# One PSUM bank per use in the expert layers, and the gathering products moved ahead of the up product

## What was changed

Each use gets banks of its own: bank 4 for gate products; bank 5 for up products, turned hidden values and places (with the slots' weights now in the same bank, columns 256 and up, and under the same signal); 6 and 7 for down products. Gathered chunks and conditioning products take 6, 7 and 4 in turn (`pool_bank`). In the stream of each of the three engines the conditioning product and the gathering move from behind the up product to between scatter and up product.

```
+                GATE_BANK, UP_BANK, DOWN_BANKS, POOL = 4, 5, (6, 7), (6, 7, 4)
+                pool_turn = [0]
+                def pool_bank():
+                    pool_turn[0] += 1
+                    return POOL[pool_turn[0] % 3]
                 def gather(g, ks):
                     for k in ks:
-                        b = next_bank(*key, "in", g, k)
+                        b = bank(pool_bank(), *key, "in", g, k)
-                def slot_weights(g):
-                    b = next_bank(*key, "weight", g)
...
+                def places(u, g=None):
+                    b = bank(UP_BANK, *key, "place", u)
                     pe.wait_ge(vector.sem, vector.at(*key, "ranks"))
                     for t in range(TT):
                         last = mm(banks[b][:, t * P:(t + 1) * P], MO.place[:, t, r:r + 1].broadcast_to([P, P]), ident,
                                   True, True)
+                    if g is not None:
+                        pe.wait_ge(vector.sem, vector.at(*key, "comb"))
+                        for i, (r, at, n, _) in enumerate(GROUPS[g]):
+                            for t in range(TT):
+                                last = mm(banks[b][0:64 * n, T + i:T + i + 1],
...
                     last.then_inc(sums.sem, sums.up(*key, "place", u))
                 def up(name, u):
-                    b = next_bank(*key, name, u)
+                    b = bank(GATE_BANK if name == "gate" else UP_BANK, *key, name, u)
                 def turn(u):
-                    b = next_bank(*key, "turned", u)
+                    b = bank(UP_BANK, *key, "turned", u)
                 def down(u):
-                    bs = [next_bank(*key, "out", u, h) for h in range(2)]
+                    bs = [bank(DOWN_BANKS[h], *key, "out", u, h) for h in range(2)]
@@ PE, the loop over u
                     if u >= 1:
                         scatter(u - 1)
+                    if layer == 0 and 0 <= u < 12:
+                        ada_more(b=pool_bank())
+                    g, ks, last_turn = gather_turns(u)
+                    gather(g, ks)
                     if u + 1 < NU:
                         up("up", u + 1)
-                    g, ks, last_turn = gather_turns(u)
-                    gather(g, ks)
                     if u >= 0:
                         down(u)
-                    if last_turn:
-                        slot_weights(g)
-                    if u + 1 < NU:
-                        places(u + 1)
-                    if layer == 0 and 0 <= u < 12:
-                        ada_more()
+                    if 0 <= u < NU - 1:
+                        places(u + 1, g if last_turn else None)
@@ ACT and DVE, the loop over u: the same move
+                    if layer == 0 and 0 <= u < 12:
+                        ada_more()
+                    if g is not None:
+                        gather(g, ks)
                     if u + 1 < NU:
...
-                    if g is not None:
-                        gather(g, ks)
```

## The computation

```
idx, wts = route(x2, w_router, b_router)             # two experts per token, and their weights
xs = x2[buf_tok].reshape(n_blocks, MOE_ROW_BLOCK, D)  # tokens gathered by expert
def expert_block(args):
    xb, e = args
    return (silu(xb @ w_gate[e]) * (xb @ w_up[e])) @ w_down[e]
ys = lax.map(expert_block, (xs, block_expert)).reshape(cap, D)
y = zeros((T, D)).at[buf_tok].add(ys * buf_w[:, None])    # scattered back with the weights
```

## Baseline

| | |
|---|---|
| median of three runs | 3540.01 us |
| profiled execution | 3539.4 us, its span 3537.6 us |
| PE busy | 2988.3 us, 84% of the span |
| DVE busy | 2192.4 us, 62% |
| ACT busy | 1529.6 us, 43% |
| mean granted clock of TensorE | 0.915 of full speed |
| first expert layer's loop | 488 to 973 us of the span |
| second expert layer's loop | 1276 to 1742 us |

### One profiled run, no edit

How to read it: one execution, slowest core, us unless ns; L and a number is a source line. 1 busy time by engine, 2 the same in 40 slices (tenths; PEclk the granted TensorE clock), 3 DMA queues, 4 the chain that set the end, 5 groups by cost and what they waited for, 6 DMA issues and landing times.

```text
span 3537.6 us, 41378 instructions
## 1 busy us (share of the span) xinstructions
PE 2988.3 (84%) x16192; PEld 2506.6 (71%) x16192; DVE 2192.4 (62%) x3324; ACT 1529.6 (43%) x2153; POOL 133.8 (4%) x175
## 2 busy tenths in 40 slices
PE   7888979988867778888679998899936778997998
PEld 6666667777656666776568987778923368996897
DVE  2233077777763477878755764547679944776576
ACT  0111035656622256666535555545520024553454
POOL 1000000000000000000000000000015400000000
PEclk9899989999988889999889998999967889998999
DMA  8444457887742257778543553244511143554353
GB/s 272 146 140 131 143 191 262 294 288 274 273 155 96 83 214 263 276 245 285 192 156 129 191 185 107 96 131 167 193 59 33 59 140 108 185 181 141 120 191 108
DMA packets 373491, 610.31 MB, mean 173 GB/s; under 512 B 9616, under 2 KB 232864, under 8 KB 373168
## 3 DMA queue, kind: packets, MB, share of 16 engines
q1 hardware_dynamic: 367328, 585.14, 48.6%
q0 software_dynamic: 5968, 22.53, 1.8%
HBM read 606.58 MB, written 1.05 MB: 172 GB/s over the span
## 4 chain that ended last, share of the span: by engine, by line
PE 70%; DVE 18%; issue 5%; ACT 5%; DMA 2%; POOL 0%; DVEq 0%; ACTq 0%; SPq 0%; POOLq 0%
PE bank L575 15%; PE bank L572 15%; PE bank L573 15%; PE bank L574 15%; DVE ARENA L1983 5%; PE bank L643 5%; DVE parts L1970 3%; DVE ARENA_R L1995 2%; ACT parts L1434 2%; DVE ARENA L1995 1%; PE bank L580 1%; ACT ARENA L1442 1%; PE bank L891 1%; PE bank L957 1%; PE bank L854 1%
## 5 line engine op out<-in xcount | busy, mean ns | idle before, releaser
L1970 DVE TENSOR_TENSOR parts<-ring,parts 128x1024 fp32r<-128x1024 f32 x896 | 1051.1, 1219 | 313.2 <-ACT parts L1434 312.3
L1434 ACT CAST parts<-ring 128x1024 fp32r<-128x1024 f32 x896 | 890.8, 1045 | 245.8 <-PE bank L574 191.9
L572 PE MATMUL bank<-ARENA_R,parts 128*128 128x256 f32 x2112 | 600.2, 284 | 49.0 <-DVE ARENA_R L1995 24.2
L574 PE MATMUL bank<-ARENA_R,parts 128*128 128x256 f32 x2112 | 597.8, 283 | 0.0
L573 PE MATMUL bank<-ARENA_R,parts 128*128 128x256 f32 x2112 | 597.7, 283 | 0.0
L572 PE MATMUL bank<-parts,ARENA_R 128*128 128x512 f32 x1184 | 488.1, 412 | 66.5 <-issue 30.0
L573 PE MATMUL bank<-parts,ARENA_R 128*128 128x512 f32 x1184 | 480.7, 406 | 0.0
L574 PE MATMUL bank<-parts,ARENA_R 128*128 128x512 f32 x1184 | 480.0, 405 | 0.0
L572 PEld LDWEIGHTS bank<-ARENA_R,parts 128*128 128x128 f32 x2112 | 406.2, 192 | 54.5 <-DVE ARENA_R L1995 27.2
L573 PEld LDWEIGHTS bank<-ARENA_R,parts 128*128 128x128 f32 x2112 | 406.1, 192 | 1.7
L574 PEld LDWEIGHTS bank<-ARENA_R,parts 128*128 128x128 f32 x2112 | 405.7, 192 | 0.0
(11 more groups left out here) (168 smaller groups left out, 3272.9 us busy)
## 6 DMA issues: line engine op xcount, KB each, us to landing
ring<-in_ffn_w_up SPq DMA_DIRECT2D x88, 1024.0 KB, 5.2
ring<-in_moe_w_gate SPq DMA_DIRECT2D x76, 1024.0 KB, 5.8
ring<-in_moe_w_up SPq DMA_DIRECT2D x76, 1024.0 KB, 7.0
ring<-in_moe_w_down SPq DMA_DIRECT2D x76, 1024.0 KB, 5.0
ring<-in_w_ada SPq DMA_DIRECT2D x56, 1024.0 KB, 5.3
ring<-in_ffn_w_down SPq DMA_DIRECT2D x44, 1024.0 KB, 4.9
ring<-in_xa_wkv SPq DMA_DIRECT2D x32, 1024.0 KB, 5.7
ring<-in_a_w_in SPq DMA_DIRECT2D x16, 1024.0 KB, 5.6
```

Of the source, the lines that this page charges most:

```text
L572: eng.matmul(o, l.hi, r.hi, start=start, stop=False)
L574: return eng.matmul(o, l.lo, r.hi, start=False, stop=stop)
L1434: eng.copy(parts_of(n, i)[0], halves_of(in_ring(n), n)[i]).then_inc(hi.sem, 1)
L1970: eng.tensor_tensor(low, halves_of(in_ring(n), n)[i], high.bitcast(F32), ALU.subtract) \
```

## A guess before measuring

PE was taken as busiest but idle for 11 to 16 us of each five units, in waits for banks. Removed waits 95 + clock 26 - new waits 66 = 55 us; 3540 - 55 = 3485 us, range 3432 to 3524.

## On the chip

The edit saved 1.5% of the run time.

The changed kernel takes 3485.18 us in the median of four runs (3483.74 to 3485.54), against 3539.39 us for the kernel before in four runs of the same chip: a ratio of 0.9846, 95% interval 0.9829 to 0.9863. The forecast was 3485, faster.

A forecast was written before the change was run, and what follows sets the result against it.

The forecast's parts named there:

- Removed waits, 95 us: PE's waits for banks before products and gathering in both expert layers: all 43.2 + 51.9 = 95 us can go.
- the rival by which they would have stayed: The waits named "issue", 38.2 us in both layers, are no bank waits and stay: 3523 us; chance 8%.
- The clock, 26 us back: Products after a wait run at a lower clock, about 34 us in both layers; three quarters, 26, come back.
- New waits, 66 us: PE waits for late DVE results: 11.5 and 7.9 us per five units, 66 us over 17 of 19 units.
- The unit worked out: Last, small unit of a group of three, second layer: waits of 1.6 (gate), 2.5 (gathering), 0.9 (down), 5.0 us.
- The banks: Banks 6 and 7 for down products were named, with the new order, as what removes PE's 95 us of waits.
- The rival drawn from it, one bank that makes the loop serial: Up product regularly finds bank 5 unread; no gain in second layer, some 20 us in first: 3520 us; chance 18%.
- a cover for the table S: In the first layer the conditioning product, 3.6 us, covers PE's wait for S before gathering.
- SP's queue: Conditioning blocks move ahead of up and down in the ring, delaying the next gate block: nothing counted, 10 us otherwise.
- PE alone bounds, 3433 us: New waits of 22 us instead of 66 and all the clock, 107 us gained: 3433 us; chance 16%.
- DVE loses its lead: Between low hidden values and stt DVE falls behind; conversion and products take turns, slower: 3598 us; chance 4%.

The follow-up runs named there:

- kernel 1: The changed kernel's new order, but all banks in the old rotation of four (slot weights stay in the places' bank): 3473.98 us, ratio 0.9814.
- kernel 9: kernel 1 with the conditioning product left at the end of the pass, so only the gathering moves: 3467.53 us, ratio 0.9798.
- kernel 10: kernel 1 with the gathering left behind the up product, so only the conditioning product moves: 3533.32 us, ratio 0.9983.
- kernel 12: kernel 9 with kernel 4's order of DVE: 3430.14 us, ratio 0.9697.
- kernel 3: The changed kernel with the last unit's turned values in bank 4 instead of 5: 3487.67 us, ratio 0.9849.
- kernel 4: The changed kernel with DVE's table S, gate sum and low hidden values ahead of the second pair of four low parts: 3453.18 us, ratio 0.9754.
- kernel 2: The changed kernel's own banks, with conditioning and gathering back in their old places on all three engines: 3668.44 us, ratio 1.0361.
- kernel 7: The changed kernel with the conditioning product left at the end of the pass, gathering alone moved: 3512.62 us, ratio 0.9922.
- kernels 5 and 11: Both with kernel 4's DVE order: 5 on kernel 1, 3450.53 us; 11 on the changed kernel, turn of 6, 7, 4 restarted each pass, 3454.55 us.
- kernel 6: kernel 1 with kernel 4's DVE order and `ada_more()` called before the moved pair; DVE's instruction order came out the same as without that call: 3450.13 us.

## Looking back

### Why the prediction was right, and where it was wrong

The time was right to the microsecond, and so was the mechanism, but for the share that it gave the banks. Two of the terms were each some 6 us too large, with opposite signs; that they cancel is luck. Five units take 123.5 and 110.0 us, where some 122 and 109 were forecast, and the loops are 21.4 and 34.0 us shorter (20 to 35).

*Removed waits, 95 us.* Right. None of the named waits is left. "Issue" before products was a wait for a bank: in the trace of the kernel before, all 18 of these waits in the two loops end 0.10 us after DVE has ended a cast of a gathered chunk. They go with the gathering's move (kernels 1 and 9) and stay without it (kernel 10). That answers the rival by which they would have stayed.

*The clock, 26 us back.* Right in kind; some 20 came. PE's busy time can't show it, since it holds more than the clock. The stretches at a granted clock of 0.50 were added up instead (sum of their lengths, then busy us of PE, its weight loads, DVE and ACT), first for the two loops of the kernel before, then for those after:

```profile
sum 53.45, PE 45.84 PEld 37.33 DVE 40.22 ACT 19.62 POOL 0.00; mean PE 4.17 PEld 3.39 DVE 3.66 ACT 1.78 POOL 0.00
sum 69.33, PE 57.12 PEld 46.58 DVE 51.90 ACT 26.27 POOL 0.00; mean PE 4.08 PEld 3.33 DVE 3.71 ACT 1.88 POOL 0.00
sum 30.92, PE 29.96 PEld 25.45 DVE 21.60 ACT 17.74 POOL 0.00; mean PE 3.75 PEld 3.18 DVE 2.70 ACT 2.22 POOL 0.00
sum 34.27, PE 30.16 PEld 25.02 DVE 25.28 ACT 23.89 POOL 0.00; mean PE 3.77 PEld 3.13 DVE 3.16 ACT 2.99 POOL 0.00
```

PE was busy at the lower level for 103.0 us before and for 60.1 after. Products that begin 0.43 us apart there begin 0.23 us apart at 1.00, so 42.8 us less are worth about 42.8 x 0.20 / 0.43 = 20 us, an estimate from these rows. By the same measure the clock cost 48 us in the two loops in all (the prediction's 34 are for the products behind the waits), and kernel 12, with 31.5 us at the lower level, gets 33 of them back.

*New waits, 66 us.* Right in place and kind, about 6 too large. Idle time fell by a net 47.7 us, so about 95 - 48 = 47 us of idle time came. But PE's busy time fell by 7.7 us and not by the clock's 20, so some 12 us came inside it. Most of these are the edges of pauses: ahead of a pause a product is listed for its full 0.39 us, where in a row the next begins after 0.23, and the first one behind a pause holds up the next for 0.34 (1452.55, 1454.24 and 1454.58 in the timeline above). That is 0.27 us a pause that no view calls idle, and by the trace PE paused 83 times in the two loops instead of 55. This makes 8 us of the 12; the rest isn't traced. With them the new waits are some 60. The unit worked out says the same: 1.6, 2.5 and 0.9 us were forecast, counted from where an undisturbed product would begin. The idle times there are 1.31, 1.83 and 0.57 us, but with their edges 1.58, 2.4 and 0.84. (In that working 10.2 and 2.0 give 12.2, not 12.5; the turn is left out of the bracket.) One wait the prediction doesn't have: in each layer's last pass, outside the 17 that it counts, the turned values wait 4.6 us for bank 5 (kernel 3), 9.2 of the 47. Nor does it have that the waits before gathering were DVE's order and could go; kernel 4 showed it.

So 95 - 66 + 26 came as about 95 - 60 + 20, and both make 55. The 60 is not measured by itself: 47 of it are, and the rest is what the sum leaves.

*The banks.* The prediction gave them a share in what goes ("with banks 6 and 7 for down products and the up product between gathering and down"). Only the second half of that sentence carried. The rule of the Trainium skill (Perfetto Trace Analysis, Optimizing Tensor Performance) that groups of products should rotate through different banks spoke against the change, and in sign it was right: 11 us in the new order (kernel 1). The rival drawn from it, one bank that makes the loop serial, is what the banks do in the old order (kernel 2). What the rule doesn't tell is that with the same rotation PE waits for 95 us in one order (the kernel before), and has none of these waits in the other (kernels 1 and 9).

*The conditioning product.* I had it as a cover for the table S. In the rotation kernel 9 leaves it at the end of the pass, and PE's gathering has no wait for S from 536 to 820 us, the stretch with conditioning products: it need not stand there. In the change it had to move for another reason, its bank (kernel 7).

*SP's queue.* Counted at nothing, with 10 us if the cover goes. The block that came late was not the next gate block that I had named but the up block, which now comes behind the conditioning: ACT waited 25.6 us for it. The comparison of kernels 1 and 9 puts the price of the conditioning's whole move at 6 to 9 us; the late block is a part of it, how large a part isn't shown. So the term was not nothing, and at most the 10 us that I had kept as its end.

*PE alone bounds, 3433 us.* The change doesn't get there. Kernel 12 does, at 3430, but by another order of DVE's and SP's streams, so it doesn't test this rival; it shows that PE's work leaves room for such a time.

*DVE loses its lead.* No: DVE's work of 372 us a loop fits into 464 and 440, and even into 437 and 413.

### What to carry to other kernels

When PE waits for a PSUM bank, ask first when its reader's turn comes in the reader's own stream, and put independent products between the write and the bank's next use. Who shares a bank matters where that next use comes soon: own banks cost 128 us in the old order (kernel 2), some 11 in the new one, and nothing that can be told with early readers (kernels 5 and 11). Try the parts of such a change singly: here one of three moves made the gain, the banks cost 11 us of it, and the conditioning's move some 6, which the intervals leave open. And see in the trace whether an edit has changed the order of instructions at all (kernel 6). Work that runs ahead (conversions for later) should stand behind, not ahead of, the small results for which another engine waits now.

### What the runs showed that I had not expected

PE's busy time is no measure of its clock. After waits of 1.31, 1.52 and 0.31 us, six small products ran at a granted clock of 0.50 and took 0.63 us instead of 0.40. Yet over both loops PE spent 42.8 us less at that level, while its busy time fell by only 7.7: more and shorter pauses put time into it that no view lists as idle.

Also, a product's length as the profile lists it isn't its cost: products overlap, each listed at 0.40 us while the next begins 0.23 us later. Sums of one line are therefore compared only with sums of that line, and windows decide.
